# Late modulation sums on other places and other buffers in a DiT layer on eight cores

### What does this kernel compute?

```python
def reference(x, c, ctx, c_ctx, w_ada, b_ada, ...):
    mod = (silu(c) @ w_ada + b_ada).reshape(1, 1, 6, D_MODEL)      # D_MODEL = 2048
    mod_c = (silu(c_ctx) @ w_ada + b_ada).reshape(1, 1, 6, D_MODEL)
    y, _ = token_mixer(x * (1 + mod[1]) + mod[0], ctx * (1 + mod_c[1]) + mod_c[0], ...)
    x = layer_norm(ALPHA * x + mod[2] * y, ln1_g, ln1_b)
    f = conv_ffn(x * (1 + mod[4]) + mod[3], w_up, ffn_conv_w, ffn_conv_b, w_down)
    return layer_norm(ALPHA * x + mod[5] * f, ln2_g, ln2_b)

def conv_ffn(h, w_up, conv_w, conv_b, w_down):
    gu = h @ w_up
    gate = dwconv_centred(gu[..., :D_FF], conv_w, conv_b)          # D_FF = 5632
    return (silu(gate) * gu[..., D_FF:]) @ w_down
```

### What does the change do?

- The late sums take the places [3, 3, 2, 0, 0] behind the tiles, 8 behind them, [3, 2, 2, 0] in the head loop and one behind each of the value steps 1 to 9; none stands ahead of the first maxima.
- They go through five buffers in place of four. Three of them lie on 12 KB of each partition that the descriptor scratch of the GpSimd DMAs gives up (4096 bytes, set by `dynamic_dma_scratch_size`; the old buffers at 76 and 32 KB are gone). The nine last sums use four of them.
- `lo_weights(hd - 1)` moves ahead of the normalising of head `hd`.
- `wv` has three buffers; `wv` 2 waits for `y_done`, later ones for the step three before. Ring slice 13 waits for `values` too and is fetched behind 14; slice 9 no longer waits for the late sums; `res` does instead, and it shares a semaphore with `fold`.

```diff
-LATE_FIRST, LATE_TILES, LATE_AFTER, LATE_HEADS = 4, [2, 2, 2, 2, 2], 8, [3, 3, 3, 1]
+LATE_TILES, LATE_AFTER, LATE_HEADS, LATE_SUMS = [3, 3, 2, 0, 0], 8, [3, 2, 2, 0], 9
+LATE_FRONT = sum(LATE_TILES) + LATE_AFTER + sum(LATE_HEADS)
+LATE_KB = [-12, -8, -4, 36, 80]
+def late_slots():
+    slots, last = [], [-1] * len(LATE_KB)
+    for m in range(LATE):
+        free = range(len(LATE_KB) if m < LATE_FRONT else 4)
+        s = min(free, key=lambda i: last[i])
+        slots.append((s, last[s], sum(x[0] == s for x in slots)))
+        last[s] = m
+    return slots
...
-    nc = bass.Bass("TRN2", target_bir_lowering=False)
+    nc = bass.Bass("TRN2", target_bir_lowering=False, dynamic_dma_scratch_size=4096)
...
-    late_w = [at(f"late_w{i}", [P, ADA], kb) for i, kb in enumerate((36, 76, 80, 32))]
+    late_w = [at(f"late_w{i}", [P, ADA], kb) for i, kb in enumerate(LATE_KB)]
...
-    wv = at("wv", [P, 2, ML_INNER], 124.75)
+    wv = [at(f"wv{i}", [P, ML_INNER], kb) for i, kb in enumerate((124.75, 128.75, 112.5))]
...
                 elif n == 9:
-                    sp.wait_ge(dve_ada_done, ADA_PARTS * KT)
                     sp.wait_ge(row_sent, 48)
...
                     sp.wait_ge(g_done, KT)
+                    if n == 13:
+                        sp.wait_ge(wv_used, KT - 1)
...
-                if k >= 2:
-                    sp.wait_ge(wv_used, k - 1)
-                sp.dma_start(wv[:, k % 2, :], io["w_v"][k]).then_inc(wv_in[k % 2], 16)
+                if k == 2:
+                    sp.wait_ge(y_done, 2)
+                if k >= 3:
+                    sp.wait_ge(wv_used, k - 2)
+                sp.dma_start(wv[k % 3][:], io["w_v"][k]).then_inc(wv_in[k % 3], 16)
...
-            sp.dma_start(res[:], io["x_own"]).then_inc(res_in, 16)
-            for n in (12, 13, 14):
+            sp.wait_ge(dve_ada_done, ADA_PARTS * KT)
+            sp.dma_start(res[:], io["x_own"]).then_inc(fold_in, 16)
+            for n in (12, 14, 13):
...
-                if m == 0:
+                slot, former, _ = LATE_SLOT[m]
+                if former >= 0:
+                    pool.wait_ge(dve_ada_done, IN_STREAM * KT + former + 1)
+                elif LATE_KB[slot] > 0:
                     pool.wait_ge(split_done, NS)
-                if m < 4:
-                    pool.wait_ge(dve_ada_done, IN_STREAM * KT - 4 + m)
-                else:
-                    pool.wait_ge(dve_ada_done, IN_STREAM * KT + m - 3)
+                if former < 0:
+                    pool.wait_ge(dve_ada_done, IN_STREAM * KT - ADA_SLOTS + slot + 1)
...
-            for m in range(LATE_FIRST):
-                add_ada_late(m)
             top(0)
             top(1)
...
+                if hd:
+                    lo_weights(hd - 1)
                 dve.wait_ge(s_used, hd + 1)
...
-                if hd:
-                    lo_weights(hd - 1)
                 for m in range(late, late + LATE_HEADS[hd]):
                     add_ada_late(m)
...
                 nc.vector.scalar_tensor_tensor(G[:, k, :], ps[:, 2 * (k % 2) + 1, 0:HROWS], modT[:, KT + k, 0:1], u, ALU.mult,
                                                ALU.add).then_inc(g_ready, 1)
+                if 1 <= k <= LATE_SUMS:
+                    add_ada_late(LATE_FRONT + k - 1)
```

More of the change, by code:

```diff
@@ L161 @@
 LATE = (ADA_PARTS - IN_STREAM) * KT
-LATE_FIRST, LATE_TILES, LATE_AFTER, LATE_HEADS = 4, [2, 2, 2, 2, 2], 8, [3, 3, 3, 1]
-assert LATE_FIRST + sum(LATE_TILES) + LATE_AFTER + sum(LATE_HEADS) == LATE
+LATE_TILES, LATE_AFTER, LATE_HEADS, LATE_SUMS = [3, 3, 2, 0, 0], 8, [3, 2, 2, 0], 9
+LATE_FRONT = sum(LATE_TILES) + LATE_AFTER + sum(LATE_HEADS)
+assert LATE_FRONT + LATE_SUMS == LATE
+LATE_KB = [-12, -8, -4, 36, 80]
[7 more added lines that the diff above has]
+    return slots
+LATE_SLOT = late_slots()
 DVE_ADA_ALL = [(n, x) for n in sorted(DVE_ADA) for x in DVE_ADA[n]]
@@ L399, in build_program @@
     dve_w_in = [sem(f"dve_w_in{s}") for s in range(ADA_SLOTS)]
+    late_in = dve_w_in[1:] + dve_w_in[:1]
     dve_ada_done, pool_own = sem("dve_ada_done"), sem("pool_own")
@@ L416, in build_program @@
                                                                                 "g_ready", "wv_used", "v_done"))
-    wv_in = [sem(f"wv_in{s}") for s in range(2)]
+    wv_in = [sem(f"wv_in{s}") for s in range(3)]
     var_ready, std_ready, hid_ready, hid_turned, ym_ready = (sem(x) for x in ("var_ready", "std_ready", "hid_ready",
@@ L421, in build_program @@
     unit_done, bank_done, halo_zeroed = (sem(x) for x in ("unit_done", "bank_done", "halo_zeroed"))
-    rows_in, res_in, gate2_done, gate2_kept = (sem(x) for x in ("rows_in", "res_in", "gate2_done", "gate2_kept"))
+    rows_in, gate2_done, gate2_kept = (sem(x) for x in ("rows_in", "gate2_done", "gate2_kept"))
     fold_in, ln1_in, ln2_in, alpha_ready = (sem(x) for x in ("fold_in", "ln1_in", "ln2_in", "alpha_ready"))
@@ L643, in fetch_late @@
             def fetch_late(m):
-                if m == 0:
+                slot, former, _ = LATE_SLOT[m]
+                if former >= 0:
+                    pool.wait_ge(dve_ada_done, IN_STREAM * KT + former + 1)
+                elif LATE_KB[slot] > 0:
                     pool.wait_ge(split_done, NS)
-                if m < 4:
-                    pool.wait_ge(dve_ada_done, IN_STREAM * KT - 4 + m)
-                else:
-                    pool.wait_ge(dve_ada_done, IN_STREAM * KT + m - 3)
-                pool.dma_start(late_w[m % 4][:], io["ada25"][IN_STREAM + m // KT, m % KT]).then_inc(dve_w_in[1 + m % 4], 16)
+                if former < 0:
+                    pool.wait_ge(dve_ada_done, IN_STREAM * KT - ADA_SLOTS + slot + 1)
+                pool.dma_start(late_w[slot][:], io["ada25"][IN_STREAM + m // KT, m % KT]).then_inc(late_in[slot], 16)
             for m in range(IN_STREAM * KT):
@@ L1114, in add_ada_late @@
             def add_ada_late(m):
-                add_ada(IN_STREAM * KT + m, late_w[m % 4], dve_w_in[1 + m % 4],
-                        len(range(1 + m % 4, IN_STREAM * KT, ADA_SLOTS)) + m // 4 + 1)
+                slot, _, used = LATE_SLOT[m]
+                fills = len(range((slot + 1) % ADA_SLOTS, IN_STREAM * KT, ADA_SLOTS))
+                add_ada(IN_STREAM * KT + m, late_w[slot], late_in[slot], fills + used + 1)
             def norm_kv():
@@ L1272, in _ @@
                     top(i + 2)
-                for m in range(LATE_FIRST + sum(LATE_TILES[:i]), LATE_FIRST + sum(LATE_TILES[:i + 1])):
+                for m in range(sum(LATE_TILES[:i]), sum(LATE_TILES[:i + 1])):
                     add_ada_late(m)
@@ L1279, in _ @@
             nc.vector.memset(ctxT[:, KVK * ROWS:], 0.0).then_inc(ctx_kept, 1)
-            late = LATE_FIRST + sum(LATE_TILES) + LATE_AFTER
-            for m in range(LATE_FIRST + sum(LATE_TILES), late):
+            late = sum(LATE_TILES) + LATE_AFTER
+            for m in range(sum(LATE_TILES), late):
                 add_ada_late(m)
@@ L1824, in values @@
                 pe.wait_ge(g_ready, k + 1)
-                pe.wait_ge(wv_in[k % 2], 16 * (k // 2 + 1))
+                pe.wait_ge(wv_in[k % 3], 16 * (k // 3 + 1))
                 if k == 0:
@@ L1830, in values @@
                     mm = nc.tensor.matmul(ps[0:NT, 4 + hd, 0:ML_V], G[:, k, hd * NT:(hd + 1) * NT],
-                                          wv[:, k % 2, hd * ML_V:(hd + 1) * ML_V], start=(k == 0), stop=(k == KT - 1))
+                                          wv[k % 3][:, hd * ML_V:(hd + 1) * ML_V], start=(k == 0), stop=(k == KT - 1))
                 mm.then_inc(wv_used if k < KT - 1 else v_done, 1)
@@ L1883, in _ @@
                     pe.wait_ge(ym_ready, 2)
-                    pe.wait_ge(res_in, 16)
+                    pe.wait_ge(fold_in, 64)
                     for c in range(4):
@@ L1895, in join_own @@
                                      stop=True).then_inc(joined, 1)
-            pe.wait_ge(fold_in, 48)
+            pe.wait_ge(fold_in, 64)
             pe.wait_ge(gated_ready, 1)
```

### Where does the old version spend its time?

The page is one execution under the profiler, slowest core; times in us unless marked ns, Lnnn a source line. Parts: engine busy times, 40 slices in busy tenths (PEclk is TensorE's granted clock), DMA queues, the critical chain, the costliest instruction groups (busy, mean ns, idle before and its releaser), DMA issues.

```text
span 1050.6 us, 12522 instructions; the slowest of 8 cores (1034.6 to 1050.6 us)
## 1 busy us (share of the span) xinstructions
PE 879.6 (84%) x4520; PEld 464.9 (44%) x4520; DVE 355.3 (34%) x486; ACT 189.3 (18%) x316; POOL 124.3 (12%) x211
## 2 busy tenths in 40 slices
PE   3598899689899795779899997999999788767765
PEld 0255566355665782356778323333333222212211
DVE  0132237985667584677655204100000000000003
ACT  0222233322112211233323001021111011100000
POOL 0000002121222121021000000222131111100000
PEclk9988899989999898888899997999999999999998
DMA  8999978888999999778496998999999999999992
GB/s 262 331 334 335 327 248 277 280 256 278 331 317 332 327 321 325 262 243 278 138 317 228 265 333 311 288 336 339 332 336 308 348 335 344 335 331 343 341 346 85
DMA packets 60391, 315.14 MB, mean 300 GB/s; under 512 B 7248, under 2 KB 7992, under 8 KB 36060
## 3 DMA queue, kind: packets, MB, share of 16 engines
q1 hardware_dynamic: 41898, 247.22, 70.8%
q0 software_dynamic: 18432, 67.12, 19.6%
HBM read 313.68 MB, written 0.57 MB: 299 GB/s over the span
## 4 chain that ended last, share of the span: by engine, by line
DMA 32%; PE 32%; SPq 19%; DVE 9%; issue 4%; ACT 2%; DVEq 0%; POOL 0%; POOLq 0%; ACTq 0%
SPq L542 18%; DMA raw<-z_w 8%; DMA wada<-ada 8%; PE ps L1923 7%; DMA ring<-stream 6%; DMA late_w<-ada 4%; DMA dve_w<-ada 4%; PE ps L1846 3%; PE ps L1863 2%; DMA wv<-w_v 2%; DVE dve_acc L1111 2%; PE ps L1830 2%; PE ps L1476 2%; PE ps L1467 2%; PE ps L1502 1%
## 5 line engine op out<-in xcount | busy, mean ns | idle before, releaser
L1923 PE MATMUL ps<-ring,x 128*64 128x512 f32 x704 | 166.7, 610 | 14.1 <-DMA ring<-stream 14.1
L1111 DVE SCALAR_TENSOR_TENSOR dve_acc<-dve_w,cT_s,dve_acc 128x1024 f32<-128x1024 f32 x90 | 115.4, 1283 | 32.9 <-DMA dve_w<-ada 27.7
L1963 PE MATMUL ps<-ring,h_all 128*64 128x512 f32 x352 | 86.0, 610 | 37.2 <-DMA ring<-stream 37.1
L1923 PEld LDWEIGHTS ps<-ring,x 128*64 128x64 f32 x704 | 47.2, 138 | 114.9 <-issue 114.1
L1149 DVE TENSOR_TENSOR mod_row<-ps,mod_row 4x512 f32<-4x512 f32 x1 | 0.7, 679 | 277.0 <-PE ps L1580 277.0
L641 POOL DMA_DIRECT2D dve_w<-ada x96 | 51.1, 533 | 339.2 <-DVE dve_acc L1111 175.3
L1476 PE MATMUL ps<-wada,cpad 128*32 128x512 f32 x256 | 42.8, 746 | 37.6 <-DMA wada<-ada 37.6
L1015 DVE TENSOR_TENSOR w_lo<-raw,w_hi 128x1024 fp32r<-128x1024 f32 x22 | 26.9, 1224 | 134.0 <-ACT w_hi L715 133.9
L1963 PEld LDWEIGHTS ps<-ring,h_all 128*64 128x64 f32 x352 | 24.9, 137 | 96.4 <-issue 96.3
L715 ACT ACTIVATE w_hi<-raw 128x1024 fp32r<-128x1024 f32 x22 | 23.3, 1058 | 158.9 <-DMA raw<-z_w 158.9
L1501 PE MATMUL ps<-hT_hi,w_hi 128*128 128x256 f32 x112 | 34.1, 304 | 21.0 <-DVE w_lo L1015 21.0
(11 more groups left out here) (278 smaller groups left out, 1344.8 us busy)
## 6 DMA issues: line engine op xcount, KB each, us to landing
ring<-stream SPq DMA_DIRECT2D x148, 1024.0 KB, 32.1
dve_w<-ada POOLq DMA_DIRECT2D x96, 512.0 KB, 8.3
wada<-ada SPq DMA_DIRECT2D x32, 1024.0 KB, 15.5
raw<-z_w SPq DMA_DIRECT2D x54, 512.0 KB, 9.2
late_w<-ada POOLq DMA_DIRECT2D x32, 512.0 KB, 5.7
wv<-w_v SPq DMA_DIRECT2D x16, 512.0 KB, 5.3
xT_s<-xT SPq DMA_DIRECT2D x4, 1536.0 KB, 18.7
xnat_s<-xnat SPq DMA_DIRECT2D x16, 384.0 KB, 7.6
```

Source lines behind the costliest of these rows:

```text
L1111: nc.vector.scalar_tensor_tensor(acc[:], w[:], cT[:, k:k + 1], acc[:], ALU.mult, ALU.add)\
L1923: mm = nc.tensor.matmul(ps[r * OWN:(r + 1) * OWN, bank, :], x1[:, k + e, NT - OWN:], w[:, e * 512:(e + 1) * 512], start=first and e < 2, s ...
L1963: mm = nc.tensor.matmul(ps[r * OWN:(r + 1) * OWN, c, :], h_all[:, f, :], ring[SLOT_OF[n]][:, cols], start=(f == 0), stop=(f == FC - 1))
```

### How fast was the old version?

| | |
|---|---|
| median of 3 runs | 1050.3 us (1050.0 to 1058.33) |
| profiled execution | 1052.1 us |
| its span, slowest core | 1050.6 us (cores 1034.6 to 1050.6) |
| busy: PE, PEld, DVE, ACT, POOL | 84%, 44%, 34%, 18%, 12% |
| DMA | 315.14 MB, mean 300 GB/s |
| PE waiting for DVE `mod_row` (420 to 620 us) | 11.9 us, once |
| PE waiting for DMA `wv` (420 to 620 us) | 4.3 us, 4 times |
| DVE waiting for DMA `dve_w` (before 395 us) | 27.7 us, 22 times |
| chain that ended last, from 755.24 us on | the DMA queue's own issues of `ring<-stream` (L542), and their DMA |

### Did it help?

The edit saved 1.1% of the run time.

The changed kernel is faster by about 1.1%: the ratio of its time to that of the kernel before is 0.989, 95% interval 0.9846 to 0.9933. Its median is 1041.75 us (1039.13 to 1074.59, 5 runs) against 1058.33 us (1050.0 to 1081.43, 5 runs). Both medians contain disturbed executions, which the ratio leaves out; 0.989 of the 1050.3 us known before is 1038.7 us, a gain of some 11.5 us (7 to 16 us by the interval).

A forecast was written before the change was run, and what follows sets the result against it. TensorE's order was taken to bound the kernel up to the join near 650 us, the weight stream after it. 1050.3 us less 19 before the value stage plus 2 in it gave 1033.3; likeliest 1033.5, range 1026 to 1041 us.

The forecast's parts named there:

- faster by more than 1%: Whole kernel: the outcome held likeliest, faster by over 1%, chance 0.82.
- What the join gains, the end gains: Join of the mixed residual, near 650 us: its gain reaches the end one for one while the ring is full.
- Without the four sums TensorE goes on 10.7 us earlier, and the warm clock gives 2.4 us more: First maxima: without four late sums ahead, TensorE resumes 10.7 us earlier; the warm clock adds 2.4 us.
- About 3 us of the waits between the tiles go: Between the tiles: sums fall from ten to eight, so about 3 us of waits ending at 452.82 us go.
- Head loop, 2.43 us for the weight split and 1 us for two sums fewer, 3.4 us together: Head loop: the earlier weight split ends a 2.43 us wait; two sums fewer give about 1 us.
- The value stage, charged with 2 us net: Value stage: nine sums fit beside TensorE's steps, but loads on saturated DMA cost 2 us net.
- 8 us of backlog: Value stage: five 0.5 MB loads at full DMA, 2.6 MB at 319 GB/s, make 8 us of backlog.
- a step of 3.9 us for the third wv buffer: Value stage: the third wv buffer covers one 3.9 us step of the DMA backlog.
- most of the 4.3 us of wv waits: Value stage: the third wv buffer also ends most of the 4.3 us of wv waits.
- The way to the other side, the smaller scratch: Early weight loads: quarter scratch makes GpSimd hold back 96 loads, doubling VectorE's 27.7 us wait; end near 1061 us.

### Why the forecast had the direction and missed the size

The forecast was a gain of 17 us, to 1033.5 us within 1026 to 1041. Measured were 1041.75 us and a ratio of 0.989, which is some 11 us, with 7 to 16 us inside its interval. That the kernel became faster by more than 1%, as held likeliest, came out narrowly (1.1%).

**The main cause of the gain is that the wait in front of the first maxima is gone, and that it is not given back in the heads.** VectorE no longer does four sums on weights that land slowly before it comes to the maxima. TensorE's wait for the modulation row fell from 11.88 to 1.07 us on core 2, and from the partition sums to the first context product it takes 34.1 us instead of 46.3 us (medians over the cores, as all stage times here). With the four sums put back ahead of the maxima in the changed kernel (and four fewer between the tiles) that stretch took 41.8 us and the ratio was 0.995, so about half of the gain went. Freeing the maxima is not enough by itself: with the four sums moved behind the tiles and nothing else changed, the kernel ran at 0.9995, since the head loop grew from 42.5 to 54.4 us. Either other part of the change keeps most of what was won. The changed kernel with all 32 sums ahead of the value stage, but the new buffers, ran at 0.9886; its head loop took 46.5 us and its value stage 58.6 us, 3.2 us less than before. The one with nine sums in the value stage, but four buffers for the late weights, ran at 0.9908. The intervals of these ratios, 0.004 to 0.007 to either side, do not tell the two from the changed kernel; the stages do.

**"What the join gains, the end gains": held as far as the runs can tell.** From the partition sums to the last values product 11.3 us went; the 67.1 us from there to the MLP are the same in all ten profiles (median of the cores), and the ratio says 11.5 us. The pause of the transfer engines in front of the MLP, which the step rests on, is still there (DMA share 0.38 from 645 to 650 us). From the MLP to the end the cores take 387 to 400 us in them, so the step cannot be tested more finely than by some us.

**"Without the four sums TensorE goes on 10.7 us earlier, and the warm clock gives 2.4 us more": held, but part of the second was lost again.** On core 2 the wait fell by 10.8 us, and from the score products behind it to the next transposes it takes 4.55 us instead of 6.90 us, 2.35 us less; the four largest products take 1.94 us instead of 3.72 us. 14 us later TensorE waits 4.01 us for the second normalising, where it had waited 3.15 us, and four like products behind it take 3.62 us where they had taken 2.97 us; that unit of work is 0.8 us longer than before. The granted clock of 430 to 435 us is 0.50, the lower level of 1.2 GHz. The Trainium skill (TensorE: Matmul & The Clock Gate, Part 1: The HAM clock gate) names the 1.2 GHz state as the one after idleness; this trace agrees, as the granted clock is 0.98 from 425 to 430 us and 0.50 from 430 to 435 us, and TensorE stood still from 427.6 to 431.6 us.

**"About 3 us of the waits between the tiles go": this step failed.** It counts the sums between the tiles, ten before and eight after, and not their places. On core 2 the waits between that for the modulation row and the first context product did not fall by 3 us but went from 8.56 to 9.04 us (6.5 to 8.6 us over the cores before, 8.5 to 9.2 us after). Three sums now stand with the folding of the modulation rows in front of the second normalising, and that wait grew from 3.15 to 4.01 us. At the last tile, where no sums are left, the 2.65 us wait for VectorE became one of 1.00 us for ScalarE's copy, but the wait for ScalarE behind it grew from 0.99 to 2.26 us. The forecast for the whole stretch was 10.7 + 2.4 + 3 = 16.1 us less, measured were 12.2 us. With the same eight sums dealt out as 1, 1, 2, 2, 2 in place of 3, 3, 2, 0, 0 those waits were 6.64 us and the stretch took 29.7 us, 16.6 us less than before: the amount was there, the order withheld 4.4 us of it.

**Head loop, 2.43 us for the weight split and 1 us for two sums fewer, 3.4 us together: held, with 4.2 us.** The 2.43 us wait for the weight split is gone. Which of the two brought how much was not taken apart.

**The value stage, charged with 2 us net: mis-sized.** It grew by 5.2 us, from 61.8 to 67.0 us. With the nine loads left out and the nine sums kept (two modulation vectors then lack nine slices) it took 58.0 us, and 58.6 us with all sums and loads ahead of it. So the sums of 1.28 us are free, as forecast, and the loads cost 9.0 us. The forecast had 8 us of backlog, but from five loads, while the 9.0 us are the cost of all nine. What it overrated is what pays for them. It set against the backlog a step of 3.9 us for the third wv buffer and most of the 4.3 us of wv waits. Without the loads those waits do go (0.0 us over the cores in the median, 3.1 us before). Beside the loads the wait for wv rose from 3.1 to 6.8 us, and the third buffer is worth about 2.1 us, as with two wv buffers the stage took 69.1 us; the cores of these two runs overlap (65.7 to 71.1 and 66.2 to 68.6 us), so that this is a rough figure. One load of wv took 17.3 us to land on core 2, and TensorE waited 3.78 us for it. The Trainium skill (DMA: Bandwidth & Descriptors, Issuing engines are not separate DMA queues) says that transfers issued by different engines run on the same 16 DMA engines and interleave; the runs agree, since GpSimd's late loads held up SyncE's wv, and without them the wait was 0.0 us.

**The way to the other side, the smaller scratch: did not happen.** With the scratch at 4096 bytes alone the ratio was 0.9996 (0.9957 to 1.0035), and VectorE waited 20 to 32 us per core for the early weights, against 23 to 37 us before.

Summed up: 3.9 us were missed between the partition sums and the first context product (16.1 forecast, 12.2 measured) and 3.2 us in the value stage (2 charged, 5.2 measured), against 0.8 us more from the heads (3.4 forecast, 4.2 measured). The forecast's own sum was loose too: its terms ahead of the value stage add up to 19.5 us, not 19, and those of the value stage, 8 less 3.9 less most of 4.3, to about nothing, where it charged 2 us. Added up as they stand, the terms would have forecast a gain of some 19 us, further off than the 17 us that were put down.

What stays open is what makes the 22 sums ahead of the heads finish 7 us sooner (medians of the cores, 12 us on core 2) in the changed kernel with all sums ahead than with the maxima alone freed. The fifth buffer, the place of three buffers on the freed scratch, the loads that start sooner for them, and the changed waits of ring slices 9 and 13 were not taken apart. The weight split moved ahead is not it, as it comes after the first head's product.

### What carries over to other kernels?

When work on an engine that is not the bottleneck is moved away from one wait, look for the next point at which that engine must be on time, and count what still stands ahead of it: here 13 us won at the maxima were lost to 12 us at the heads when nothing else was changed, and eight sums between the tiles cost 4.4 us more in one order than in another. Price such filler work by its loads as well as its instructions: here the nine sums were free and their 4.7 MB cost 9 us. Do not count a whole step for an extra buffer where the DMA engines have no idle time: here it gave about half of one.

### What did the runs show that was not expected?

- The new places of the nine sums are a draw: moved back ahead of the value stage they lengthen the heads by 8.2 us (38.3 to 46.5) and shorten the values by 8.4 us (67.0 to 58.6), ratios 0.989 and 0.9886.
- More buffers did not make the first four late loads start sooner: each still waits for one of VectorE's last early sums. With the four sums put back ahead of the maxima, VectorE waited 2.93, 4.76, 2.48 and 2.48 us for them on core 2. Whether a start well ahead of that would end the wait was not tried.
- The start of the partition sums, which nothing in these kernels should move, lay between 401.9 and 410.6 us in ten profiles (median of the cores). A difference of 2.6 us there, as between before and after, says nothing.
